# Value rows in the retention's drain, their norm on VectorE, and a new order around the first u step

### What is the reference?

```python
h = x @ p['w_in']
u  = gelu(h[..., OFF_AU:OFF_AV]);  va = gelu(h[..., OFF_AV:OFF_RQ])      # 4 groups x 256
va = _standardize(va) * p['sgu_ln_g'] + p['sgu_ln_b']                    # per group of 256
ya = _spatial_gate(u, va, p['sgu_w'], p['sgu_b']) @ p['w_proj_a']        # branch A
# branch B: retention, 8 heads, per-head norm and gate                   -> yb
# branch C: mq = h[..., OFF_MQ:];  keys and values = mem @ w_mem_k, w_mem_v
#           softmax(mq @ mk^T / 16) @ mv (samples: cached mk, mv)         -> yc
merged = sum_b sigmoid(gate_b) * y_b;  x1 = LN(alpha*x + merged @ w_out)
y = LN(alpha*x1 + SwiGLU(x1))
```

### Which lines change?

Five of the nine first-block value rows (`va_row`) are projected inside the five drain steps, each between the small matmuls, with PSUM banks 0 to 2, and ScalarE takes the gelu of the first four there. The bias moves from GpSimd to VectorE: the norm is now two passes of scalar_tensor_tensor per 256 columns, (y - mean) * gain and then * rstd + bias. GpSimd issues the last memory block after the last value row is projected, ahead of its last power. Some buffers change place. Two query units go ahead of two others and the sample scores move with them. In the first u step the first u unit comes ahead of the scores, and two sample rows move into it; so the sample rows end one step earlier.

```diff
-        WSF = f32(37104, 1024)...      # tables of the gate and vh: other places
+        WSF = f32(35056, 1024)...
...
+        q_units = q_units[0:10] + q_units[12:14] + q_units[10:12] + q_units[14:]
-        score_at = {14: 0, 17: 1, 20: 2, 23: 3}
+        score_at = {15: 0, 18: 1, 21: 2, 23: 3}
-        pv_of = {s: (3 * s - 3, 3 * s - 2, 3 * s - 1) for s in range(1, 6)}
-        pv_of[6] = (15,)
+        pv_of = {s: (3 * s - 1, 3 * s, 3 * s + 1) for s in range(1, 5)}
+        pv_of.update({0: (0, 1), 5: (14, 15)})
...
# TensorE
+            ring_d = banks((0, 1, 2))
+            def va_row(n, i, ring_):
+                p = ring_.take(t, "va", (n, i), (va_act, ("g", n, i)))
+                for k in range(16):
+                    x = t.matmul(p, xT[:, i, k, :], WV[n][:, k, :], start=k == 0, stop=k == 15)
+                x.then_inc(*va_mm(n, i))
             for step in range(B_STEPS):
...
+                else:
+                    if step == len(b_items):
+                        t.wait_ge(*wv_in[0][0])
+                    va_row(0, step - len(b_items), ring_d)
...
-            va_rows(0)
+            for i in range(N_DRAIN, NT):
+                va_row(0, i, ring)
             t.wait_ge(*mem_in[0])
             mem_rows(0)
...
             for s in range(8):
-                scores(s)
+                if s:
+                    scores(s)
                 t.wait_ge(*wu_in[s % 2][s])
                 u_unit(s, 0)
+                if s == 0:
+                    scores(s)
+                    accv = [...]
...
# ScalarE
+                if not it and step - len(b_items) < 4:
+                    v_gelu(step - len(b_items))
...
# VectorE, norm_rows(x)
-                    z = v.tensor_scalar(yq, yq, amv[s][:, q, 0:1], ars[s][:, q:q + 1], ALU.subtract, ALU.mult)
-                v.tensor_tensor(y, y, LNA[:, n * 512:(n + 1) * 512], ALU.mult).then_inc(*a_dve("g", x))
+                    z = v.scalar_tensor_tensor(yq, yq, amv[s][:, q, 0:1], LNA[:, c0:c0 + 256], ALU.subtract, ALU.mult)
+                v.wait_ge(*a_pool["rstd", x])
+                    z = v.scalar_tensor_tensor(to, yq, ars[s][:, q:q + 1], LNA[:, 1024 + c0:1280 + c0], ALU.mult, ALU.add)
+                z.then_inc(*a_dve("vb", x))
...
# VectorE, first u step
                     row_max(NOWN)
+                    z_bias(0, 0)
                     row_max(0)
-                    z_bias(0, 0)
...
# GpSimd
             for x in range(len(va_items)):
+                if x == VA_LAST:
+                    g.wait_ge(*va_mm[1, NOWN])
+                    mem_load(3)
                 g.wait_ge(*a_dve["var", x])
                 g.tensor_tensor(ars[x % 2][:, 0:2], atm[x % 2][:, 0:2], halfpow[:, 0:2], ALU.pow)...
-                if x:
-                    rows_bias(x - 1)
...
-            g.wait_ge(*va_mm[1, NOWN])
-            mem_load(3)
-            rows_bias(VA_LAST)
```

More of the change, by code:

```diff
@@ L195, in build_program @@
         LNA = f32(26096, 2048)
[L196 to L199, removed]
+        WSF = f32(35056, 1024).rearrange("p (w g i) -> p w g i", w=2, g=4)
+        BSB = f32(33520, 1024).rearrange("p (w g i) -> p w g i", w=2, g=4)
+        WSB = bf(34544, 512).rearrange("p (w g i) -> p w g i", w=2, g=4)
+        vh = [f32(36116 + i * 512, 512) for i in range(4)]
         vlb = [bf(47344 + i * 512, 512) for i in range(NT)]
@@ L209, in build_program @@
         qmT = bf(28912, 4608).rearrange("p (k n) -> p k n", k=8)
-        kTp = bf(33520, 1024).rearrange("p (k m) -> p k m", k=8)
-        vp = bf(34544, 1024).rearrange("p (t n) -> p t n", t=2)
+        kTp = bf(35056, 1024).rearrange("p (k m) -> p k m", k=8)
+        vp = bf(36080, 1024).rearrange("p (t n) -> p t n", t=2)
         kb = bf(32240, 1024).rearrange("p (t n) -> p t n", t=2)
@@ L337, in s0_of @@
             return s0[(2 * h + bp // 4) % 3][:, (bp % 4) * 2:(bp % 4) * 2 + 2, :]
-        B_STEPS = len(b_items) + 5
+        N_DRAIN = 5
+        B_STEPS = len(b_items) + N_DRAIN
         m_groups = (("g0", (4, 5)), ("a", (0,)), ("g1", (6, 7)), ("b", (1, 2)), ("g2", (8, 9)), ("c", (3,)))
@@ L470, in pe_program @@
                     x.then_inc(*ds_mm(*it))
[L473 to L479, removed]
             def mem_rows(j):
@@ L487, in mem_rows @@
                     x.then_inc(*c_pe("mkv", j, mt))
-            va_rows(0)
+            for i in range(N_DRAIN, NT):
+                va_row(0, i, ring)
             t.wait_ge(*mem_in[0])
             mem_rows(0)
-            va_rows(1)
+            t.wait_ge(*wv_in[1][0])
+            for i in range(NT):
+                va_row(1, i, ring)
             mem_rows(1)
@@ L580, in pe_program @@
             t.wait_ge(*va_act["vb", VA_LAST])
-            t.wait_ge(*a_pool["vb", VA_LAST])
+            t.wait_ge(*a_dve["vb", VA_LAST])
             t.wait_ge(*a_dve["wsb"])
             for s in range(8):
-                scores(s)
+                if s:
+                    scores(s)
                 t.wait_ge(*wu_in[s % 2][s])
                 u_unit(s, 0)
+                if s == 0:
+                    scores(s)
+                    accv = [banks((6 + n,)).take(t, "cs", (n,), (c_dve if n else c_act, ("cs", n))) for n in range(2)]
                 if s:
@@ L592, in pe_program @@
                     u_unit(s, 2)
-                    turn_p(s)
                 else:
@@ L596, in pe_program @@
                     u_unit(s, 2)
-                if s == 1:
-                    accv = [banks((6 + n,)).take(t, "cs", (n,), (c_dve if n else c_act, ("cs", n))) for n in range(2)]
                 for b in pv_of.get(s, ()):
                     sample_rows(b)
+                if s == 0:
+                    turn_p(s)
                 rows_c(s, 0)
@@ L710, in cast_s0, with v_gelu @@
                 copy(s0bf[:, hf * 8:hf * 8 + 8, :], s0[(2 * h + hf) % 3]).then_inc(*s0_cast(h, hf))
+            def v_gelu(x):
+                n, i = va_items[x]
+                a.wait_ge(*va_mm[n, i])
+                if x >= 4:
+                    a.wait_ge(*a_dve["vb", x - 4])
+                if x == 12:
+                    a.wait_ge(*cvs_out[0])
+                    a.wait_ge(*va_act["vb", 8])
+                a.activation(vh[x % 4], bank("va", n, i), AF.Gelu_apprx_tanh).then_inc(*va_act("g", n, i))
             cast_s0(0, 0)
@@ L790, in rows_cast @@
             def rows_cast(x):
-                a.wait_ge(*a_pool["vb", x])
+                a.wait_ge(*a_dve["vb", x])
                 n = va_items[x][0]
@@ L800, in mem_out @@
                     copy(mst[j % 2][:, mt, :], bank("mkv", j, mt)).then_inc(*c_act("ms", j, mt))
[L802 to L809, removed]
+            for x in range(4, len(va_items)):
+                v_gelu(x)
                 if x == 8:
@@ L878, in act_program @@
                     u_gelu(s, 2)
-                if s == 6:
+                if s == 5:
                     a.wait_ge(*c_pe["pv", 15])
@@ L1026, in norm_rows @@
             def norm_rows(x):
-                y, s, n = vh[x % 4], x % 2, va_items[x][0]
+                y, s, (n, i) = vh[x % 4], x % 2, va_items[x]
+                v.wait_ge(*lna_in[0])
+                for q in range(2):
+                    c0 = n * 512 + q * 256
+                    z = v.scalar_tensor_tensor(y[:, q * 256:(q + 1) * 256], y[:, q * 256:(q + 1) * 256], amv[s][:, q, 0:1],
+                                               LNA[:, c0:c0 + 256], ALU.subtract, ALU.mult)
+                z.then_inc(*a_dve("n", x))
+                v.wait_ge(*a_dve["n", x])
                 v.wait_ge(*a_pool["rstd", x])
                 for q in range(2):
-                    yq = y[:, q * 256:(q + 1) * 256]
-                    z = v.tensor_scalar(yq, yq, amv[s][:, q, 0:1], ars[s][:, q:q + 1], ALU.subtract, ALU.mult)
-                z.then_inc(*a_dve("n", x))
-                v.wait_ge(*a_dve["n", x])
-                v.wait_ge(*lna_in[0])
-                v.tensor_tensor(y, y, LNA[:, n * 512:(n + 1) * 512], ALU.mult).then_inc(*a_dve("g", x))
+                    c0 = n * 512 + q * 256
+                    to = y[:, q * 256:(q + 1) * 256] if i == NOWN else vlb[i][:, c0:c0 + 256]
+                    z = v.scalar_tensor_tensor(to, y[:, q * 256:(q + 1) * 256], ars[s][:, q:q + 1],
+                                               LNA[:, 1024 + c0:1280 + c0], ALU.mult, ALU.add)
+                z.then_inc(*a_dve("vb", x))
             def mem_kept(j):
@@ L1045, in dve_program @@
                 if x >= 2:
-                    v.wait_ge(*a_dve["n", x - 2])
+                    v.wait_ge(*a_dve["vb", x - 2])
                 for q in range(2):
@@ L1066, in dve_program @@
             mem_kept(1)
-            v.wait_ge(*a_pool["vb", VA_LAST])
+            v.wait_ge(*cvs_out[1])
+            v.wait_ge(*va_act["vb", VA_LAST])
             mem_kept(2)
@@ L1352, in u_load @@
             def u_load(c):
-                g.wait_ge(*(u_mm[c - 2, 2] if c >= 2 else a_dve["wsb"]))
+                g.wait_ge(*(u_mm[c - 2, 2] if c >= 2 else c_dve["kv", 3, 1]))
```

(10 more changed lines are left out.)

### What did one profiled run look like?

The page is one execution under the profiler, slowest core; times in us unless marked ns, Lnnn a source line. Parts: engine busy times, 40 slices in busy tenths (PEclk is TensorE's granted clock), DMA queues, the critical chain, the costliest instruction groups (busy, mean ns, idle before and its releaser), DMA issues.

```text
span 2809.7 us, 43161 instructions; the slowest of 8 cores (2782.0 to 2809.7 us)
## 1 busy us (share of the span) xinstructions
PE 2624.8 (93%) x15802; PEld 1382.4 (49%) x16048; DVE 910.0 (32%) x1906; ACT 549.7 (20%) x1171; POOL 361.9 (13%) x513
## 2 busy tenths in 40 slices
PE   6999999989689999999999887899999999999994
PEld 2466666654346554555545443454455445445542
DVE  2246566654215221222212186012111211121147
ACT  1334443431125211111111045100000000000002
POOL 2010000113211211111100023100000000000005
PEclk9999999999899999999999999999999999999997
DMA  9865544448787634444343832632541543163223
GB/s 166 177 128 136 136 126 120 115 118 159 136 144 123 109 55 70 75 76 65 56 69 68 158 97 68 107 55 36 108 74 31 101 73 69 23 112 71 51 42 135
DMA packets 71451, 269.56 MB, mean 96 GB/s; under 512 B 8016, under 2 KB 10192, under 8 KB 61136
## 3 DMA queue, kind: packets, MB, share of 16 engines
q0 software_dynamic: 55008, 201.06, 42.1%
q1 hardware_dynamic: 16240, 65.74, 6.7%
HBM read 437.91 MB, written 29.88 MB: 166 GB/s over the span
## 4 chain that ended last, share of the span: by engine, by line
PE 79%; DMA 10%; DVE 5%; issue 4%; ACT 1%; POOL 1%; DVEq 0%; POOLq 0%; another core or an unknown queue 0%; ACTq 0%; SPq 0%
PE ps L666 23%; PE ps L623 22%; PE ps L675 12%; PE ps L439 7%; PE ps L407 3%; PE ps L381 2%; PE ps L391 2%; DMA arena<-w_mem 2%; DMA st_s<-arena 2%; DMA arena<-w_out 2%; PE ps L643 2%; PE ps L577 2%; DMA arena<-xT_pre 1%; DMA arena<-w_mq 1%; PE ps L512 1%
## 5 line engine op out<-in xcount | busy, mean ns | idle before, releaser
L666 PE MATMUL ps<-arena 128*128 128x512 bf16 (+1 forms) x4144 | 687.8, 326 | 25.4 <-DVE arena L1172 13.2
L623 PE MATMUL ps<-arena 128*128 128x512 bf16 (+1 forms) x3792 | 623.3, 326 | 4.9 <-DMA arena<-w_mix 2.4
L666 PEld LDWEIGHTS ps<-arena 128*128 128x128 bf16 x4224 | 355.1, 98 | 358.1 <-issue 28.2
L623 PEld LDWEIGHTS ps<-arena 128*128 128x128 bf16 x3840 | 322.1, 98 | 306.2 <-issue 4.9
L675 PE MATMUL ps<-arena 128*128 128x512 bf16 x1552 | 340.7, 379 | 1.7
L1241 DVE TENSOR_TENSOR arena<-arena,ps 128x512 bf16<-128x512 f32 x132 | 73.0, 554 | 623.9 <-PE ps L666 613.3
L439 PE MATMUL ps<-arena 128*128 128x512 bf16 x1097 | 254.0, 379 | 2.9
L675 PEld LDWEIGHTS ps<-arena 128*128 128x128 bf16 x1584 | 154.6, 98 | 186.1
L929 ACT ACTIVATE arena<-ps 128x512 f32<-128x512 f32 x132 | 64.6, 490 | 875.4 <-PE ps L666 875.4
L890 ACT ACTIVATE arena<-ps 128x512 f32<-128x512 f32 (+1 forms) x144 | 70.6, 490 | 548.6 <-PE ps L623 547.5
L439 PEld LDWEIGHTS ps<-arena 128*128 128x128 bf16 x1152 | 111.9, 98 | 122.2 <-issue 1.7
(11 more groups left out here) (155 smaller groups left out, 2111.7 us busy)
## 6 DMA issues: line engine op xcount, KB each, us to landing
arena<-w_gu POOLq DMA_DIRECT2D x88, 512.0 KB, 7.4
arena<-w_mix POOLq DMA_DIRECT2D x160, 256.0 KB, 9.1
arena<-w_ret POOLq DMA_DIRECT2D x8, 3072.0 KB, 26.3
arena<-w_fd POOLq DMA_DIRECT2D x16, 1152.0 KB, 10.2
arena<-state SPq DMA_DIRECT2D x16, 1024.0 KB, 4.9
st_s<-arena SPq DMA_DIRECT2D x16, 1024.0 KB, 6.4
arena<-w_mem POOLq DMA_DIRECT2D x4, 2048.0 KB, 17.8
arena<-ckT POOLq DMA_DIRECT2D x16, 512.0 KB, 18.9
```

The costliest lines, as they stand in the source:

```text
L623: x = t.matmul(over(p, gi) if src is xT else p[:, 0:n], w[:, k % 8, :], toks(src, k, gi), start=k == 0, stop=k == nk - 1)
L666: x = t.matmul(p[:, 0:n], wgu[(2 * c + q) % 6][:, k, :], mT[:, k, o:o + n], start=k == 0, stop=k == 15)
```

### How fast was the old version?

| what | value |
|---|---|
| median of the runs | 2815.42 us (2814.89, 2815.42, and one of 3228.97) |
| profiled execution | 2811.31 us, span 2809.7 us (slowest core; the others from 2782.0) |
| TensorE busy | 2624.8 us, 93% of the span |
| VectorE, ScalarE, GpSimd busy | 910.0, 549.7, 361.9 us |
| chain that ended last | TensorE 79%, DMA 10%, VectorE 5%, issue 4% |
| mean granted TensorE clock | 0.976 (slowest core) |

### What did the forecast say?

Between 616 and 845 us TensorE was taken to wait mostly for transfers. The drain's gain was lost to later loads; +3 - 2 - 7.5 - 1 gave about -8 us, so 2807 us, range 2797 to 2816 us.

### What happened to the run time?

Change in run time: +0.16%.

| kernel | median | beside it, before | ratio, 95% interval |
|---|---|---|---|
| changed | 2818.87 us | 2815.32 us | 1.0016 [1.0009, 1.0024] |
| changed, measured again | 2815.91 us | 2812.09 us | 1.0012 [1.0000, 1.0023] |

The change costs 0.16%, some 4 us. The forecast was 8 us less than before. The medians are over all runs; the ratios and their intervals leave out the runs in which the cores of one die showed a lower granted clock, and over the runs that are left the first row reads 2818.5 us against 2814.4 us.

The account below looks back on a forecast made before the run.

Parts of the forecast that it names:

- +3 us (the last memory block): Last memory block, freed from one row's work but behind ScalarE's store wait: issued 3 us later, query units begin 3 us late.
- -2 us (the query stage): Query units: the 5.3 us wait for query weights goes, but only 2 us of this last.
- -8.5 us (the first u step and the sample rows): First u step covers ScalarE waits, 7.5 us in the sum; sample value rows end one step earlier, 1 us at mixing weights.
- the drain's gain would be lost to the later issue: Retention drain: rows and drain end about 10 us earlier, but TensorE then waits some 20 us for the first memory block.
- The delay of the transpose, "about 7 us": Drain's last transpose comes about 7 us later, and with it the issue of second value block and first memory block.
- its other side: 2820 us if sample store and last memory block slip by over 10 us and last keys too; over 2% slower: 0.01.

Follow-up runs that it names:

- early-block kernel: Changed kernel, five value rows kept in the drain, but the first memory block issued ahead of the wait for the drain's last transpose: 2811.31 us, ratio 0.9996.

### Why was the prediction wrong?

The forecast was 2807 us, 8 us under before, and the change measured 2818.9 us against 2815.3 us. The main cause: the five value rows set into the retention's drain delay the drain's last transpose by 11.3 us (from 14.0 to 25.3 us after the last projection, by the issue behind it), and two weight loads are issued only after it. With these rows alone put back behind the drain the kernel took 2806.3 us (before beside it: 2812.4 us; the changed kernel, measured twice, 2818.9 and 2815.9 us). With the rows put back and the first memory block also issued early it took 2806.4 us, ratio 0.9979 [0.9969, 0.9989], clear of the changed kernel's 1.0016 [1.0009, 1.0024]; with the early block and the rows kept in the drain it took 2811.3 us.

How the late block reaches the rest is read from the trace: ScalarE copies the first memory rows ahead of its next gelu, stands 22.5 us for them, and so the sample rows are stored 76.9 us after the last projection in place of 64.1 us. ScalarE needs this store landed for a later gelu, and the last memory block is issued behind the value rows that follow.

The forecast was the sum of +3 us (the last memory block), -2 us (the query stage) and -8.5 us (the first u step and the sample rows). Each of the three missed by about 4 us on the same side, so together they make the 11.6 us between that sum and the 4.1 us below:

- **That the drain's gain would be lost to the later issue: right.** TensorE then stood 18.9 us for the first memory block; 20 us were forecast. The gain itself was half as large: the first nine value rows were done 5.3 us earlier and not 10.
- **The delay of the transpose, "about 7 us": wrong.** It was 11.3 us, and 12.7 to 13.0 us on three of the eight cores. The forecast counted five rows of 3.6 us and 3 us of small matmuls, 21 us, and no wait. To the end of the transpose it took 24.8 us, in which TensorE waited 0.98, 2.28 and 0.92 us for ScalarE. The first of these stood there before the change too; the other two come behind a gelu, the first of them with a table load of 1.28 us, that ScalarE does ahead of the copies which the small matmuls need. That is read from the timeline; no run took the gelus alone out.
- **The last memory block "3 us later": wrong, mis-sized by 3.7 us.** It was issued 6.7 us later. The mechanism was as forecast: ScalarE waits for the store of the sample rows (15.4 us after, 17.0 us before), and VectorE takes 3.35 us per row where it took 2.93 us. With the rows put back the block was issued 5.3 us earlier than before the change (97.9 and 103.2 us after the last projection); that is the earlier place in GpSimd's order less the slower norm, which no run parts. The rows in the drain took 12.0 us (97.9 to 109.9 us). So the error is mostly that of the step above: a start 11 us late and not 7.
- **The query stage, "of this only 2 us last": wrong, nothing was gained.** The 4.5 us wait for query weights (5.3 us on core 2) went, but TensorE's wait for the sample keys grew from 2.1 to 8.0 us, and the stage from the last memory rows to the last scores took 86.2 us in place of 84.7 us. The last scores start 75.1 us after the last memory rows end, and 74.9 us before the change; over the cores of both kernels it is 73.5 to 79.2 us, and the DMA engines are busy all the while at 174 to 175 GB/s. I read this as a stage set by its transfers, in which a wait removed early comes back at the keys; no run tests it. By the new score places also five query units, where there were six, lie between the score step that frees the last keys' buffers and the step that uses these keys; what that adds was not tried.
- **The first u step and the sample rows, "7.5 and 1 us": right in kind, half in size.** From the last scores to the mixing it took 104.4 us in place of 108.8 us, 4.4 us. The waits of 3.9 and 3.1 us for ScalarE went, but a wait of 3.6 us of the sample rows for ScalarE came in their place; the mixing weights' wait of 2.3 us went; and the first u unit, now right behind a wait of 5.3 us, ran in 5.15 us against 4.31 us.
- The sum of what was measured up to the start of the mixing, 6.7 + 0.3 (the last block's landing) + 1.5 - 4.4, is 4.1 us (core 1 of both), and the medians differ by 3.6 us.

The forecast had named a case like this as its other side: 2820 us, if the sample store and the last memory block slipped by over 10 us and the last keys with them. The store slipped by 12.8 us and the block by 6.7 us. But the range ended at 2816 us, below that case, as the delay at its root was put at 7 us.

What of the drain's idle time can be had? With the rows kept in the drain, issuing the first memory block as soon as the sample state is stored took TensorE's 18.9 us wait away, yet the kernel only fell to 2811.3 us. ScalarE then waited 12.5 us for the prompt state's store and 26.1 us for the sample rows' store. With these stores left out as well it took 2789.5 us, and 2797.8 us with the stores left out and the rows behind the drain (there the block kept its usual place). So the idle time is worth some 7 to 8 us, once two more waits are out of the way, and not before. How much of the rest is VectorE's slower norm, the query order or the first u step was not tried one by one, nor a kernel that keeps both stores and gives them other buffers.

### What carries over to other kernels?

Before work is moved into an idle stretch, ask which transfers are released by the last instruction of that stretch: the work delays them by what doesn't fit into the stretch's waits (here 11.3 us for five rows of 3.6 us), and where the next stage is fed by them the delay comes back as a wait. Issue the released loads from the buffers' true last use, not from the last event of the stage, and then look for the next wait in line, here a store that an engine needs landed before it reuses a buffer. Count an in-order engine's own new work (gelu and table load ahead of copies) into each step of a pipeline's drain. And in a stage whose transfers never rest, don't count a removed wait as a gain before it is measured.

### What did the runs show of the hardware?

A store's time to landing depends on what loads were issued ahead of it. The prompt state's store, 1 MB, landed in 4.9 us in the changed kernel, where it went out 7 us before the memory block (core 1), and in 36.5 us where that block was issued 2.3 us before it (core 7). Over the eight cores it is 4.5 to 5.1 us and 32.3 to 50.7 us. In the kernel with the early block and the rows behind the drain the store went out 1.1 us ahead of the block (core 0), and it landed in 5.1 to 5.6 us over the eight cores. The issues of the early-block kernel, core 7, 630 to 760 us (KB each, median us to landing):

```profile
arena<-w_av POOLq DMA_DIRECT2D x1, 2048.0 KB, 21.6
...
st_p<-arena SPq DMA_DIRECT2D x1, 1024.0 KB, 36.5
...
cv_s<-arena SPq DMA_DIRECT2D x2, 256.0 KB, 20.2
```

The loads come from GpSimd's queue and the store from SyncE's, so another queue did not shield it. The Trainium skill, "Trainium Kernel Development and Optimization", Key Constraints, says that transfers issued from SyncE's, ScalarE's and GpSimd's queues run on the same 16 DMA engines and interleave; by the 36.5 us here the trace agrees that they share. The store landed at 672.1 us, after both 2 MB blocks around it: the memory block issued at 633.4 us and the value block issued at 642.3 us, which landed at 663.9 us.

In the changed kernel, core 1, TensorE stood 18.9 us, and the 32 memory matmuls behind it took 9.73 us; before the change they took 7.07 us after a wait of 2.3 us. The granted clock was 0.72 over these matmuls, that is partly at 1.2 and partly at 2.4 GHz, and 1.00 over those of before. It adds 2.7 us to the wait itself.
